# A decoder layer's first stage: modulation with fp32 stationary weights, in two halves of the channels

### Which function is being tuned?

```python
def rmsnorm(x, w):
    return x * lax.rsqrt(jnp.mean(x * x, axis=-1, keepdims=True) + RMS_EPS) * w

def hybrid_layer(x, c, ...):
    mod = (jax.nn.silu(c) @ p['w_ada'] + p['b_ada'])[:, None, :]     # c: 9 rows of 1024; w_ada: 1024 x 6144
    sh1, sc1, g1, sh2, sc2, g2 = jnp.split(mod, 6, axis=-1)
    h = rmsnorm(x, p['norm_pre_mix']) * (1 + sc1) + sh1
    q, k, v, g, xr, gr = jnp.split(h @ p['w_in'], SPLITS, axis=-1)
    ...                                # retention, RG-LRU, gates, projection, then a gated FFN with sh2, sc2, g2
```

### Which lines change?

The four chunks are no longer split and transposed. Each slab's 128x128 blocks become the stationary operand of plain fp32 matmuls, with the nine columns of `csil` moving, so that the result lands by channels. The order is by halves of the channels: first the chunks of scale and shift for channels 0 to 511, then those for 512 to 1023. The squares of `x` are still taken by ScalarE, but summed over the tiles on VectorE, and TensorE adds over partitions once. VectorE, not GpSimd, scales `x_in`. `x` is loaded in two halves; the first three slabs of the projections are ordered among the sixteen slabs or just behind them.

```diff
-            load_to(START_SLABS + 1)
+            for half, chunks in enumerate(START_HALVES):
+                for j, c in enumerate(chunks):
+                    for i in range(ADA_PARTS):
+                        n = (2 * half + j) * ADA_PARTS + i
+                        sp.dma_start(ada_raw[:, n, :], w["w_ada"][c, i]).then_inc(ada_in[n], 16)
+                        if n == 1:
+                            sp.dma_start(con[:], w["con"]).then_inc(con_in, 16)
+                load_to(half)
+            load_to(2)
             sp.wait_ge(h_ready, KD)
...
-            for k in range(KD):
-                pe.wait_ge(sq_ready, k + 1)
+            def start_modulation(half):
+
+                for n in range(half * 2 * ADA_PARTS, (half + 1) * 2 * ADA_PARTS):
+                    j, i = divmod(n - half * 2 * ADA_PARTS, ADA_PARTS)
+                    pe.wait_ge(ada_in[n], 16)
+                    for kk in range(2):
+                        for t in range(ADA_CHUNK // P):
+                            at = (j * (ADA_CHUNK // P) + t) * NSEQ
+                            mm = nc.tensor.matmul(ps[:, 4 + half, at:at + NSEQ],
+                                                  ada_raw[:, n, kk * ADA_CHUNK + t * P:kk * ADA_CHUNK + (t + 1) * P],
+                                                  csil[:, 2 * i + kk, :], start=j == 0 and i == 0 and kk == 0 and t == 0,
+                                                  stop=i == ADA_PARTS - 1 and kk == 1, skip_group_check=True)
+                    if n == 5:
+                        total_of_input()
+                mm.then_inc(start_modulated, 1)
+
+            def total_of_input():
+                pe.wait_ge(con_in, 16)
+                pe.wait_ge(x_summed, 1)
                 for half in range(2):
                     mm = nc.tensor.matmul(ps[:, 6 + half, 0:HALF], ccol("ones"),
...
-            for c in range(ADA_START + 1):
-                if c < ADA_START:
-                    for q in range(c * ADA_PARTS, (c + 1) * ADA_PARTS):
-                        modulation(q)
-                if c:
-                    pe.wait_ge(row_ready, c)
-                    ada_turn(ada_row0[:, (c - 1) % 2, :], ps[:, 4, 8 * NSEQ * (c - 1):], turned0)
+            for half in range(2):
+                start_modulation(half)
...
+            def start_channels(half):
+
+                ks = slice(half * KD // 2, (half + 1) * KD // 2)
+                for k in range(ks.start, ks.stop):
+                    do(V.tensor_tensor(x_in[:, k, :], x_in[:, k, :], rs_in[:], ALU.mult))
+                dve.wait_ge(start_modulated, half + 1)
...
+            for half in range(2):
+                start_channels(half)
+                split_to(half)
...
-            pool.wait_ge(rs_ready, 1)
-            for k in range(KD):
-                do(G.tensor_tensor(x_in[:, k, :], x_in[:, k, :], rs_in[:], ALU.mult), x_scaled, wait=False)
```

More of the change, by code:

```diff
@@ L82 @@
 START_SLABS = ADA_START * ADA_PARTS
+START_HALVES = ((2, 0), (3, 1))
 def gamma(h):
@@ L194, in chunk_slab @@
         pl.step(("ad", c, "w", i), ("ad", c))
-        if i == 0 and c >= ADA_START:
+        if i == 0:
             pl.use_pair(("ad", c), 2)
@@ L238, in unit @@
             mean(h - 1)
-    for j in range(START_SLABS):
-        chunk_slab(j)
     for n in range(NR):
@@ L357, in hybrid_layer_kernel @@
         ada_raw = sb(start, "ada_raw", [P, START_SLABS, COLS])
-        ada_row0 = sb(start, "ada_row0", [2 * NSEQ, 2, ADA_CHUNK])
         start.close()
@@ L434, in hybrid_layer_kernel @@
         ffn.close()
-        vec_in, con_in, x_loaded, rg_in = sem("vec_in"), sem("con_in"), sem("x_loaded"), sem("rg_in")
+        vec_in, con_in, rg_in = sem("vec_in"), sem("con_in"), sem("rg_in")
+        x_loaded = [sem(f"x_loaded{i}") for i in range(2)]
         ada_in = [sem(f"ada_in{i}") for i in range(START_SLABS)]
@@ L454, in hybrid_layer_kernel @@
         dve_step, act_step, pool_step = sem("dve_step"), sem("act_step"), sem("pool_step")
-        row_ready, turned0, cond_ready = sem("row_ready"), sem("turned0"), sem("cond_ready")
+        cond_ready, cond_split, start_modulated = sem("cond_ready"), sem("cond_split"), sem("start_modulated")
+        x_squared, x_added, x_summed, x_totalled = (sem(n) for n in ("x_squared", "x_added", "x_summed", "x_totalled"))
         sq_ready, sq_used, sq_added, std_ready = (sem(n) for n in ("sq_ready", "sq_used", "sq_added", "std_ready"))
@@ L548, in raw_slab @@
                         pl.kinds[kind][n - RAW] if n >= RAW else None)
-            if n < START_SLABS:
-                return ada_raw[:, n, :], ada_in[n], 16, None
-            n -= START_SLABS
             return (ada_late[:, n % ADA_RING, :], late_in[n % ADA_RING], 16 * (n // ADA_RING + 1),
-                    pl.kinds[kind][START_SLABS + n - ADA_RING] if n >= ADA_RING else None)
+                    pl.kinds[kind][n - ADA_RING] if n >= ADA_RING else None)
         def scores(j):
@@ L599, in _ @@
             sp.dma_start(vec[:], w["vec"]).then_inc(vec_in, 16)
-            sp.dma_start(x_in[:], w["x"]).then_inc(x_loaded, 16)
-            sp.dma_start(con[:], w["con"]).then_inc(con_in, 16)
-            load_to(START_SLABS + 1)
+            for i in range(2):
+                k = slice(i * KD // 2, (i + 1) * KD // 2)
+                sp.dma_start(x_in[:, k, :], w["x"][:, k, :]).then_inc(x_loaded[i], 16)
+            for half, chunks in enumerate(START_HALVES):
[7 more added lines that the diff above has]
+            load_to(2)
             sp.wait_ge(h_ready, KD)
@@ L682, in modulation @@
                 c, i = divmod(q, ADA_PARTS)
-                if c >= ADA_START and i == 0:
+                if i == 0:
                     take_pair(("ad", c))
-                dst = ps[:, c if c < ADA_START else 4, :]
+                    if c == ADA_START:
+                        pe.wait_ge(cond_split, 1)
+                dst = ps[:, 4, :]
                 s = pl.slab[("ad", c, "w", i)]
@@ L716, in add_squares @@
                     mm.then_inc(done, 1)
-            pe.wait_ge(con_in, 16)
-            for k in range(KD):
-                pe.wait_ge(sq_ready, k + 1)
+            def start_modulation(half):
[15 more added lines that the diff above has]
+                pe.wait_ge(x_summed, 1)
                 for half in range(2):
                     mm = nc.tensor.matmul(ps[:, 6 + half, 0:HALF], ccol("ones"),
-                                          sq_in[:, k % 2, half * HALF:(half + 1) * HALF],
-                                          start=k == 0, stop=k == KD - 1)
-                mm.then_inc(sq_used, 1)
+                                          rs_in[:, half * HALF:(half + 1) * HALF], start=True, stop=True)
+                mm.then_inc(x_totalled, 1)
             pe.wait_ge(cond_ready, 1)
-            for c in range(ADA_START + 1):
-                if c < ADA_START:
-                    for q in range(c * ADA_PARTS, (c + 1) * ADA_PARTS):
-                        modulation(q)
-                if c:
-                    pe.wait_ge(row_ready, c)
-                    ada_turn(ada_row0[:, (c - 1) % 2, :], ps[:, 4, 8 * NSEQ * (c - 1):], turned0)
+            for half in range(2):
+                start_modulation(half)
             def recurrent_gates(n):
@@ L955, in _ @@
             for k in range(KD):
-                add_squares(pre2, sqn[:, k % 2, :], k, KD, 2 * KD, sq_used)
+                add_squares(pre2, sqn[:, k % 2, :], k, KD, KD, sq_used)
             for n in range(NF):
@@ L990, in evacuate, with hi_of_first @@
                 do(A(halves(dst), out_tile(key), func, **kw), *took(key), wait=False)
[L992 to L1000, removed]
-                for k in range(KD):
+            def hi_of_first(half):
+                act.wait_ge(samples_ready, half + 1)
+                for k in range(half * KD // 2, (half + 1) * KD // 2):
                     if k % 2:
@@ L1011, in hi_of_second @@
                 for k in range(KD):
-                    act.wait_ge(x_scaled, KD + k + 1)
+                    act.wait_ge(x_scaled, k + 1)
                     t = a_tmp[:, k % 2, 0:SEQ]
@@ L1029, in _ @@
             do(A(tiny[:, 1, 0:NR], tiny[:, 0, 0:NR], ACT.Exp, scale=-1.0), lru_e, wait=False)
-            act.wait_ge(x_loaded, 16)
             for k in range(KD):
-                square(x_in[:, k, :], sq_in, k, sq_used, k - 1)
-            split_to(RING - 1)
-            act.wait_ge(sq_used, KD)
+                if k % (KD // 2) == 0:
+                    act.wait_ge(x_loaded[2 * k // KD], 16)
+                if k >= 2:
+                    act.wait_ge(x_added, max(k - 2, 1))
+                do(A(sq_in[:, k % 2, :], x_in[:, k, :], ACT.Square), x_squared, wait=False)
+            act.wait_ge(x_totalled, 1)
             act.wait_ge(eps_ready, 1)
@@ L1037, in _ @@
                wait=False)
[L1038 to L1044, removed]
+            for half in range(2):
+                split_to(half)
+                hi_of_first(half)
             def gates(n):
@@ L1246, in _ @@
```

(45 more changed lines are left out.)

### What does the profiler show before the change?

The page is one execution under the profiler, slowest core; times in us unless marked ns, Lnnn a source line. Parts: engine busy times, 40 slices in busy tenths (PEclk is TensorE's granted clock), DMA queues, the critical chain, the costliest instruction groups (busy, mean ns, idle before and its releaser), DMA issues.

```text
span 1542.5 us, 24001 instructions
## 1 busy us (share of the span) xinstructions
PE 1422.0 (92%) x10168; PEld 1311.7 (85%) x10168; DVE 859.4 (56%) x1022; ACT 568.5 (37%) x769; POOL 281.9 (18%) x352
## 2 busy tenths in 40 slices
PE   5798887899999999999999999999499999999994
PEld 2498777789999788889879988999399999999993
DVE  4699999844436367537635854773743333332224
ACT  5477666543333332323133232434332222212220
POOL 3364555100012313311320231000200000000002
PEclk9799998999999999999999999999699999999997
DMA  7122112465442524432541443223022222232321
GB/s 319 69 70 68 56 58 86 132 208 169 163 158 94 177 89 148 155 117 85 176 163 62 147 154 123 79 95 145 0 83 92 87 86 93 82 91 76 88 76 58
DMA packets 49499, 172.70 MB, mean 112 GB/s; under 512 B 5488, under 2 KB 5616, under 8 KB 49008
## 3 DMA queue, kind: packets, MB, share of 16 engines
q1 hardware_dynamic: 39024, 135.51, 26.9%
q0 software_dynamic: 9216, 33.56, 6.5%
q10 hardware_dynamic: 1152, 2.10, 0.4%
HBM read 149.82 MB, written 21.32 MB: 111 GB/s over the span
## 4 chain that ended last, share of the span: by engine, by line
PE 64%; DVE 6%; ACT 1%; issue 1%; ACTq 0%; DVEq 0%
PE ps L644 54%; PE ps L853 2%; PE ps L864 2%; PE ps L836 1%; PE ps L880 1%; PE ps L890 1%; PE ps L882 1%; DVE mo L1645 1%; DVE x_res L1646 1%; PE ps L711 1%; DVE s_lo L1458 0%; PE ps L793 0%; DVE rsn L1641 0%; PE ps L806 0%; DVE work L1523 0%
## 5 line engine op out<-in xcount | busy, mean ns | idle before, releaser
L644 PE MATMUL ps<-h_hi,w_hi 128*128 128x272 f32 x2240 | 475.8, 294 | 40.6 <-DVE w_lo L1276 22.3
L644 PE MATMUL ps<-h_hi,w_lo 128*128 128x272 f32 x2240 | 467.6, 291 | 0.0
L644 PE MATMUL ps<-h_lo,w_hi 128*128 128x272 f32 x2240 | 466.2, 290 | 0.0
L644 PEld LDWEIGHTS ps<-h_hi,w_hi 128*128 128x128 f32 x2240 | 359.2, 191 | 51.8 <-issue 39.6
L1276 DVE TENSOR_TENSOR w_lo<-raw,w_hi 128x1024 fp32r<-128x1024 f32 (+3 forms) x204 | 246.4, 1208 | 233.2 <-ACT w_hi L982 229.9
L644 PEld LDWEIGHTS ps<-h_lo,w_hi 128*128 128x128 f32 x2240 | 356.6, 191 | 0.0
L644 PEld LDWEIGHTS ps<-h_hi,w_lo 128*128 128x128 f32 x2240 | 354.0, 191 | 0.0
L982 ACT ACTIVATE w_hi<-raw 128x1024 fp32r<-128x1024 f32 (+3 forms) x204 | 203.0, 995 | 219.8 <-PE ps L644 178.1
L1811 POOL TENSOR_TENSOR mo<-mo,rsn 128x512 f32<-128x512 f32 x6 | 9.6, 1597 | 566.6 <-DVE rsn L1641 566.6
L1558 DVE SCALAR_TENSOR_TENSOR state<-state,ps 128x512 f32<-128x512 f32 x64 | 41.1, 684 | 111.3 <-PE ps L890 111.2
L644 PE MATMUL ps<-a_hi,w_hi 128*128 128x272 f32 x352 | 73.6, 291 | 2.1 <-DVE a_lo L1285 2.1
(11 more groups left out here) (228 smaller groups left out, 2010.5 us busy)
## 6 DMA issues: line engine op xcount, KB each, us to landing
raw<-in_w_head SPq DMA_DIRECT2D x48, 512.0 KB, 3.6
raw<-in_w_fin SPq DMA_DIRECT2D x44, 512.0 KB, 3.5
ada_late<-in_w_ada SPq DMA_DIRECT2D x32, 512.0 KB, 4.2
state<-in_state POOLq DMA_DIRECT2D x32, 512.0 KB, 4.2
out_rs<-state POOLq DMA_DIRECT2D x32, 512.0 KB, 3.5
raw<-in_w_rnn SPq DMA_DIRECT2D x24, 512.0 KB, 3.7
ada_raw<-in_w_ada SPq DMA_DIRECT2D x16, 512.0 KB, 14.4
raw<-in_w_bret SPq DMA_DIRECT2D x16, 512.0 KB, 3.5
```

Of the source, the lines that this page charges most:

```text
L644: mm = nc.tensor.matmul(dst[:, half, :], a, b[:, half * HALF:(half + 1) * HALF], start=first and j == 0, stop=last and j == 2)
```

### How fast was the old version?

| what | before |
|---|---|
| time, median of three runs (lowest to highest) | 1546.73 us (1546.11 to 1549.68) |
| span of the profiled execution | 1542.5 us |
| TensorE matmul busy | 1422.0 us (92%) |
| TensorE weight load busy | 1311.7 us (85%) |
| VectorE / ScalarE / GpSimd busy | 859.4 / 568.5 / 281.9 us |
| TensorE on the chain that ended last | 64% of the span |
| mean granted TensorE clock | 0.970 |
| DMA rate from 10 to 30 us | 420 GB/s |

### What was expected?

TensorE was taken to bound the kernel nearly everywhere, VectorE's slab splitting its first stage. Second projection ending near 60 us against 78.5 saves about 18 us, mostly kept: 1546.7 less 17 is 1530 us, range 1520 to 1552.

### Faster or slower?

New time over old: 1.0033, so close to no change.

| what | before | after |
|---|---|---|
| time, median (lowest to highest, 7 runs each) | 1548.61 us (1546.11 to 1549.68) | 1553.19 us (1549.9 to 1556.21) |
| ratio to before, 95% interval | | 1.0033 (1.0022 to 1.0044) |
| span of the profiled execution | 1542.5 us | 1554.1 us (its own time 1556.21 us) |
| first projection matmul | 60.64 us | 66.99 us |
| third projection begins | 78.60 us | 81.75 us |

A forecast was written before the change was run, and what follows sets the result against it.

The forecast's parts named there:

- VectorE's splits of the modulation slabs bounded the stage before, and the change takes them away: First stage: VectorE splits sixteen modulation slabs from 32.1 to 52.7 us, about 2 us each; the change takes this off the path.
- 256 loads at 0.12 us, 31 us in all, with about 4 us for a cold start: Modulation on TensorE: 256 back-to-back loads of 128 columns, 31 us, plus about 4 us cold start, ending near 44 us.
- the 10 ns added for issue: Modulation weight loads: some 10 ns of issue added to about 111 ns for 128 columns, giving 0.12 us per load.
- the rest of the sum: After the modulation: second projection ends near 60 us, about 18 us saved against 78.5 us, 17 kept, giving 1530 us.
- The other side, priced at 1552 us: Modulation: nine columns leave the array mostly idle; at half clock loads take about 60 us, ending near 70; slower given 0.23.
- The row that it leaned on: Profile before the change: TensorE's granted clock fell to half from 49.5 us on, after being busy 2.45 of 4.5 us.
- The first slab at 9 us: Start of the modulation: the first slab should be there at about 9 us.
- The first half of the channels is finished before the modulation ends, and the second half needs some 8 us more: First stage: first half finished by the modulation's end near 44 us; second half some 8 us more, second projection ending near 60.
- The next slab, loaded early, is ready: Third projection: the recurrent branch's second slab, before split only at 77.23 us, is loaded early and ready near 60 us.
- TensorE, which bounds what follows, keeps most of what the stage saves: After the first stage: of about 18 us saved there, 17 us reach the end, 1546.7 to 1530 us.

### Why was the prediction wrong?

The kernel became slower by 0.33% (ratio 1.0033; medians 1548.61 and 1553.19 us) because TensorE ran the new modulation at half clock: 256 weight loads, each with a matmul of only nine columns behind it, took 0.213 us each, and the first projection matmul came at 66.99 us instead of 60.64. With the same loads and 126 moving columns the loads fell to 0.107 us, the first projection came at 41.51 us, and the kernel took 1529.4 us.

- **VectorE's splits of the modulation slabs bounded the stage before, and the change takes them away: right.** They left the path; VectorE then waited 15.5 us for TensorE.
- **256 loads at 0.12 us, 31 us in all, with about 4 us for a cold start: the step that failed.** The price at full clock was nearly right: 0.11 us was measured with the engine warmed, and 0.107 to 0.113 with 126 columns, so that the 10 ns added for issue show in no run. What failed is the assumption that loads back to back bring the clock to 2.4 GHz and keep it there. They ran at 1.2 GHz throughout; with wide matmuls put ahead, the granted clock was 1.00 at the first loads and 0.50 from 15 us on, though TensorE had not paused since 11.63 us. The cold start was thus not 4 us but the whole stage, and the modulation ended at 67 us, not 44. With 126 columns it ended after 3.5 us with 18 loads, a cost of some 1.6 us; the modulation was then over at 41.5 us, the second projection at about 57 us (forecast: near 60), and the 1529.4 us are close to the forecast of 1530, so the rest of the sum held.
- **The other side, priced at 1552 us: it came about.** The forecast named it (nine columns leave the array mostly idle, loads about 60 us, the end near 70 us) and gave slower 0.23. The loads took 54.8 us, and 1553.19 us lies just above the range. Its reason, the nine columns, is borne out by the run with 126. The row that it leaned on showed something else, a clock that fell after TensorE had been busy for only 2.45 of 4.5 us; in the new modulation TensorE was busy for 10.00 of 10 us.
- **The first slab at 9 us: nearly right.** It was 10.57 us.
- **The first half of the channels is finished before the modulation ends, and the second half needs some 8 us more: right.** They were done at 47.6 us and, after the end at 67 us, at 74.2 us.
- **The next slab, loaded early, is ready: right.** Before, TensorE sat idle for 2.9 us ahead of the third projection, which began at 78.60 us; after, the three projections follow each other without a gap and the third begins at 81.75 us. So of the 6.35 us by which the first projection is later, 3.2 us are won back, and 3.15 us of lag are left there. The medians differ by 4.6 us; where the rest arises in the timed executions is not shown. In the two profiled ones the lag grows to 11.6 us, and 4.4 us of that come in the 10 us from 547.4 us that only the one after spends at half clock.
- **TensorE, which bounds what follows, keeps most of what the stage saves: right.** With half of the loads left out the first projection came 27.2 us earlier and the kernel was 25.6 us faster than with all of them.

The Trainium skill, page "TensorE: Matmul & The Clock Gate", section "What's actually happening", says that the throttled clock is the default and that activity releases it. The trace agrees on the default, 0.213 us a load from the start, and on the release in the run with 126 columns, 0.107 us a load after the first 3.5 us. With nine columns TensorE was busy for 10.00 of 10 us and the throttle was not released. The same page, section "LDWEIGHTS (loading the stationary operand)", gives the number of columns divided by 1.2 as a load's time in ns, which makes an estimate of 107 ns for 128 columns. At full clock the spacing measured agrees (0.107 to 0.113 us); at half clock it was 0.213 us, so here that figure holds only with the full clock granted.

### What carries over to other kernels?

Turning a matmul round, so that the large matrix is stationary and few columns move, makes a stage of weight loads, and a busy TensorE is then no proof of a full clock (here it was busy from 10.57 to 67 us at half clock): price such a stage at both clocks before choosing. Where the few columns can be repeated, as here 126 for nine, the extra streaming hid behind the loads and paid for itself. Read the clock from the durations of a known shape next to the stage (272 columns: 0.65 or 0.41 us a pair) where the clock column has shown no change yet.

### What did the runs show of the hardware?

TensorE can be busy without a gap and stay at half clock. With eight wide matmuls ahead, the granted clock went from 1.00 to 0.50 at about 15 us, between loads of 128 columns with nine moving columns each, and stayed at 0.50 until the projections had run for 4 us, from 65.2 to about 69.3 us. The loads had run without a pause since 11.63 us; a pause of 1.45 us ahead of them may have had a part in the fall, but not in the 50 us that followed. And matmuls with fourteen times the columns finished sooner: 160 of them in 18.03 us against 34.14 us. Further on, about the same idle time had different ends in two executions: after 2.28 us TensorE went on at full clock in the kernel before, after 2.38 us it went on at half clock in the changed one.
